# A mixture-of-experts block: the second block of token rows is turned only when the next pass has it, and one weight chunk is copied ahead of a table load

## The edit

The count `x_turned` and its companions `xT` and `xT_hi` become one for each block. On TensorE the second block of the next pass is turned only if the next pass has over 128 rows, which TensorE reads into a register there; ScalarE's copy and VectorE's split of that block stand under the same condition, and the other branch only counts on. ScalarE reads the next pass's rows after the body and no longer before it. In one-block passes `high(p, 4)` stands ahead of the tiny sigmoid `warm`, at which the sigmoid table is loaded. The first two blocks, before the loop, are turned as before.

```diff
             def turn(n, b):
                 pe.wait_ge(s(f"x{b}"), 16 * n + 16)
-                pe.wait_ge(s("xT"), PB * n + b + 1)
+                pe.wait_ge(s("xT0"), n + b + 1)
+                if b == 0:
+                    pe.wait_ge(s("xT1"), n + 1)
                 for k in range(KD):
                     ins = nc.tensor.transpose(turned[:, k, :], x_rows[:, b, k * P:(k + 1) * P], ident[:, :])
-                ins.then_inc(s("x_turned"), 1)
+                ins.then_inc(s(f"x_turned{b}"), 1)
...
+                def turn_second(p):
+                    rows_next = rows_left(pe, p + 1)
+                    with pe.If(rows_next > P):
+                        turn(p + 1, 1)
+                    with pe.Else():
+                        pe.sem_inc(s("x_turned1"), 1)
+
                 def body_one():
-                    pe.wait_ge(s("xT"), PB * p + 2)
+                    pe.wait_ge(s("xT0"), p + 2)
...
                     down_raw(p, 2)
-                    turn(p + 1, 1)
+                    turn_second(p)
                     down_raw(p, 3)
...
                     down(p, 2, 2)
-                    turn(p + 1, 1)
+                    turn_second(p)
                     down(p, 3, 2)
...
+                    high(p, 4)
                     nc.scalar.activation(warm[:, :], ident[:, 0:1], ACT.Sigmoid).then_inc(s("warm"), 1)
-                    high(p, 4)
                     for j in range(G1):
...
                     y_out(blocks, 0)
-                    high_x(p + 1, 1)
+                    if last:
+                        act.sem_inc(s("xT_hi1"), 1)
+                    else:
+                        with act.If(rows_next > P):
+                            high_x(p + 1, 1)
+                        with act.Else():
+                            act.sem_inc(s("xT_hi1"), 1)
...
                     rows = rows_left(act, p)
-                    rows_next = rows_left(act, p + 1)
                     for big in (False, True):
...
                                 body_one()
+                            rows_next = rows_left(act, p + 1)
...
-                    low_x(p + 1, 1)
+                    if last:
+                        dve.sem_inc(s("xT1"), 1)
+                    else:
+                        with dve.If(rows_next > P):
+                            low_x(p + 1, 1)
+                        with dve.Else():
+                            dve.sem_inc(s("xT1"), 1)
...
-                    pool.wait_ge(s("x_turned"), PB * n + b + 1)
+                    pool.wait_ge(s(f"x_turned{b}"), n + 1)
```

More of the change, by code:

```diff
@@ L1253, in _ @@
             pe.sem_inc(s("done"), C)
-            pe.sem_inc(s("x_turned"), PB)
+            pe.sem_inc(s("x_turned0"), 1)
+            pe.sem_inc(s("x_turned1"), 1)
             pe.sem_inc(s("act_turned"), G1)
@@ L1386, in body_two @@
                 def body_two():
-                    pe.wait_ge(s("xT"), PB * p + PB + 1)
+                    pe.wait_ge(s("xT0"), p + 2)
+                    pe.wait_ge(s("xT1"), p + 2)
                     for c in range(2 * G1):
@@ L1416, in high_x @@
                 m = (P, LAST)[b]
-                act.wait_ge(s("x_turned"), PB * n + PB + b + 1)
-                nc.scalar.activation(xT[:, :, 0, b * P:b * P + m], turned[:, :, 0:m], ACT.Copy).then_inc(s("xT_hi"), 1)
+                act.wait_ge(s(f"x_turned{b}"), n + 2)
+                nc.scalar.activation(xT[:, :, 0, b * P:b * P + m], turned[:, :, 0:m], ACT.Copy
+                                     ).then_inc(s(f"xT_hi{b}"), 1)
             high(0, 0)
@@ L1554, in _ @@
             dve.sem_inc(s("act_rows"), G1)
-            dve.sem_inc(s("xT"), 1)
+            dve.sem_inc(s("xT0"), 1)
+            dve.sem_inc(s("xT1"), 1)
             nc.vector.memset(b1[2 * E_:, :].bitcast(F32), 0.0).then_inc(s("padded"), 1)
@@ L1584, in low_x @@
                 m = (P, LAST)[b]
-                dve.wait_ge(s("xT_hi"), PB * n + b + 1)
+                dve.wait_ge(s(f"xT_hi{b}"), n + 1)
                 nc.vector.tensor_tensor(xT[:, :, 1, b * P:b * P + m], turned[:, :, 0:m],
-                                        xT[:, :, 0, b * P:b * P + m].bitcast(F32), ALU.subtract).then_inc(s("xT"), 1)
+                                        xT[:, :, 0, b * P:b * P + m].bitcast(F32), ALU.subtract).then_inc(s(f"xT{b}"), 1)
             select(0)
```

## The computation

```python
def expert_block(args):
    xb, e = args
    h = xb @ w1[e] + b1[e]                       # 1024 -> 2048
    glu = jnp.minimum(h[..., ::2], SWIGLU_LIMIT)
    lin = jnp.clip(h[..., 1::2], -SWIGLU_LIMIT, SWIGLU_LIMIT)
    act = glu * jax.nn.sigmoid(SWIGLU_ALPHA * glu) * (lin + 1.0)
    return act @ w2[e] + b2[e]                   # 1024 -> 1024
```

## Baseline

| what | value |
|---|---|
| time, median of 3 runs | 2620.97 us (2616.98 to 2627.48) |
| profiled execution: its own time / its span | 2626.09 us / 2624.4 us |
| busy: TensorE (PE), its weight loads (PEld), VectorE, ScalarE | 93%, 75%, 64%, 52% |
| table loads at the start of a one-block pass (L1454) / a two-block pass (L1493) | 19 / 13 |
| transposes of token rows (L1262) in the whole program | 528, eight to a block, 66 blocks |
| TensorE's wait at L1270 for `act_in` (L1620), 900 to 2300 us | 19.2 us in 15 waits, longest 1.7 us |
| ScalarE's idle time before `high` (L1413), by what ended it | TensorE: 156.4 us of 165.3 us; no DMA named |

### One profiled run, no edit

How to read it: one execution, slowest core, us unless ns; L and a number is a source line. 1 busy time by engine, 2 the same in 40 slices (tenths; PEclk the granted TensorE clock), 3 DMA queues, 4 the chain that set the end, 5 groups by cost and what they waited for, 6 DMA issues and landing times. The chain is left out here.

```text
span 2624.4 us, 38731 instructions
## 1 busy us (share of the span) xinstructions
PE 2444.4 (93%) x12202; PEld 1974.1 (75%) x12203; DVE 1687.3 (64%) x2611; ACT 1370.7 (52%) x1843; POOL 287.7 (11%) x359
## 2 busy tenths in 40 slices
PE   6899999998974999999999999999999999999598
PEld 5566677776863777879887878789788998897476
DVE  6465553344355787776777776776667667766386
ACT  3344444444213566655656656665556555656342
POOL 1111111010141000000000000000000000000144
PEclk9999999998976999999999999999999999999799
DMA  4054434415738999876969966986769666768943
GB/s 125 9 183 145 144 98 145 137 38 181 194 70 235 321 359 346 315 250 214 354 219 348 328 244 222 348 291 220 264 216 347 220 217 225 252 220 306 342 156 125
DMA packets 331655, 588.51 MB, mean 224 GB/s; under 512 B 17496, under 2 KB 106072, under 8 KB 331520
## 3 DMA queue, kind: packets, MB, share of 16 engines
q1 hardware_dynamic: 306016, 506.53, 55.9%
q0 software_dynamic: 16192, 47.11, 5.7%
q10 hardware_dynamic: 9376, 33.95, 3.8%
HBM read 500.98 MB, written 86.56 MB: 224 GB/s over the span
## 5 line engine op out<-in xcount | busy, mean ns | idle before, releaser
L1549 DVE TENSOR_TENSOR e_lo<-raw,e_hi 128x2048 fp32r<-128x2048 f32 x346 | 791.0, 2287 | 191.9 <-ACT e_hi L1413 188.8
L1413 ACT ACTIVATE e_hi<-raw 128x2048 fp32r<-128x2048 f32 x346 | 657.8, 1911 | 203.9 <-PE e_prod L1351 91.3
L1311 PE MATMUL e_prod<-e_xT,e_hi 128*128 128x448 f32 x1456 | 486.5, 385 | 1.7 <-ACT e_y L1440 1.7
L1313 PE MATMUL e_prod<-e_xT,e_lo 128*128 128x224 f32 x1664 | 410.6, 267 | 0.0
L1289 PE MATMUL e_prod<-e_hi,e_xT 128*128 128x512 f32 x1216 | 396.1, 397 | 0.0
L1313 PEld LDWEIGHTS e_prod<-e_xT,e_lo 128*128 128x128 f32 x1664 | 326.8, 196 | 6.0 <-issue 2.1
L1311 PEld LDWEIGHTS e_prod<-e_xT,e_hi 128*128 128x128 f32 x1456 | 283.5, 195 | 22.0 <-ACT e_y L1440 5.0
L1289 PEld LDWEIGHTS e_prod<-e_hi,e_xT 128*128 128x128 f32 x1216 | 230.0, 189 | 54.4 <-issue 1.9
L1289 PE MATMUL e_prod<-e_lo,e_xT 128*128 128x512 f32 x608 | 241.4, 397 | 0.0
L1351 PE MATMUL e_prod<-e_hi,e_act_hi 128*128 128x512 f32 x568 | 229.8, 405 | 0.0
L1351 PE MATMUL e_prod<-e_lo,e_act_hi 128*128 128x512 f32 x568 | 224.1, 395 | 0.0
(11 more groups left out here) (341 smaller groups left out, 3856.2 us busy)
## 6 DMA issues: line engine op xcount, KB each, us to landing
raw<-in_w_e_dram SPq DMA_DIRECT2D x388, 1024.0 KB, 9.7
scratch_y<-m_zeros SPq DMA_DIRECT2D x23, 2048.0 KB, 10.5
scratch_y<-e_y ACTq DMA_DIRECT2D x32, 512.0 KB, 8.2
m_w_raw<-in_w_in_dram SPq DMA_DIRECT2D x24, 512.0 KB, 4.4
scratch_y<-e_y ACTq DMA_DIRECT2D x13, 384.0 KB, 9.5
raw<-in_x_dram SPq DMA_DIRECT2D x8, 512.0 KB, 4.0
m_w_raw<-in_w_out_dram SPq DMA_DIRECT2D x8, 512.0 KB, 4.8
m_kT<-in_x_dram SPq DMA_DIRECT2D x8, 512.0 KB, 5.7
```

Of the source, the lines that this page charges most:

```text
L1311: nc.tensor.matmul(out[:, :, 0:BR], w_hi[:, k, cols], xT[:, kk, :, :], start=kk == 0, stop=False)
L1313: ins = nc.tensor.matmul(out[:, 1, 0:BR], w_lo[:, k, cols], xT[:, kk, 0, :], start=False, stop=False)
L1413: nc.scalar.activation(hi[c % (AHEAD + 1)][:, :, :], raw[c % RAW][:, :, :], ACT.Copy).then_inc(s("hi"), 1)
L1549: nc.vector.tensor_tensor(lo[slot][:, :, :], raw[c % RAW][:, :, :], hi[slot][:, :, :].bitcast(F32), ALU.subtract).then_inc(s("lo"), 1)
```

## Expected

TensorE was taken to set the pace, lacking mostly one wait for the first activation, with weights close behind. Summed: 2621 - 40 (23 turns, 17 wait) + 9 + 2 = 2592 us, between 2574 and 2613.

## Timing with the edit

Run time went down by 0.90%.

| | before | after |
|---|---|---|
| median of the runs, us | 2621.99 (2616.98 to 2627.48) | 2601.32 (2594.14 to 2602.81) |
| ratio | 1 | 0.9910, 95% interval 0.9892 to 0.9928 |
| profiled execution: time / span, us | 2626.09 / 2624.4 | 2594.14 / 2592.4 |
| TensorE, weight loads, VectorE, ScalarE, busy us | 2444.4, 1974.1, 1687.3, 1370.7 | 2423.9, 1949.8, 1670.8, 1381.8 |

The kernel became 20.7 us faster by the medians. The traced execution of after is the fastest of its four and that of before is 4 us above its median, so lengths read from traces show a larger gain than the medians do. Of the four engine rows, ScalarE alone works longer than before, although it makes 19 copies fewer.

What follows compares the result with a forecast made beforehand.

Steps and rivals of the forecast that it cites:

- TensorE sets the pace in one-block passes: In a run of one-block passes TensorE is busy 39.06 of 40 us; the DMA share is 0.97 at 352 GB/s.
- A skipped turn: Between third and fourth down chunk, eight transposes go when the next pass has one block: 1.20 us each, 23 us.
- The copy of chunk 4, ahead of the table load: At a one-block pass's start, split and first activation begin 1.4 us earlier, just in time: 17 of 19.2 us waiting go.
- 9 us given back: In the one long run of some eight one-block passes, weight transfers take back 8 x 1.1 = 9 us.
- A register read and a branch on TensorE in every pass: In the middle of the down projection: 2 us added; if they empty the queue, 32 at 1.7 us cost 54 us.

## Review

### Why the total came out near the forecast and most of its terms did not

The time fell from 2621.99 to 2601.32 us, where 2592 us was predicted. The main cause of the gain is two things of about the same size: 19 second-block turns (eight transposes each) left out, which alone gave 14.4 us, and ScalarE's read of the next pass's rows moved from ahead of the body to behind it, which alone gave 12.1 us. The third thing, the copy of chunk 4 put ahead of the tiny sigmoid at which the table is loaded, cost time: alone it made the kernel 13.1 us slower, and with it undone the changed kernel has a ratio of 0.9876 to the one before, against 0.9910 with it.

- *TensorE sets the pace in one-block passes, with the weight transfers close behind.* Held. TensorE is busy 37.25 and 37.94 of 38 us in two windows there after the change, and each of the single edits shows in its waits or in its work, and in the time.
- *A skipped turn takes 1.20 us off TensorE, 19 of them 23 us.* The mechanism was right, the size was not: 0.87 to 0.90 us each, 17 us. The 1.20 us ran from the first weight load of the transposes to the first weight load of the next chunk. The loads of that chunk then came closer together than usual (two in 0.30 us, where 0.43 us apart is their pace), so part of it was made up at once. Measured over the whole stretch, from the third down chunk to the next pass, it is 7.55 less 6.66, 0.89 us.
- *The copy of chunk 4, ahead of the table load, starts 1.4 us earlier and ends TensorE's wait for the first activation: 17 us.* This step failed. In every trace the first activation of the one-block body has a load ahead of it, whether that is the sigmoid or the copy; with the swap the copy got one, and the sigmoid a second. That is 38 loads where there were 19. The copy's start after the first load moved from 1.40 to 1.29 us only, while the copies behind it began 4.94 us after that load where they had begun 3.51 us after it. VectorE's splits slid with them, and TensorE waited for the second activation too. With the swap alone its matmuls' wait for the activations, 21.4 us between 822 and 2440 us of the trace of the kernel before, stayed at 22.0 us.
- *What did end the wait.* With only the register read moved, that wait fell to 4.8 us; with only the turns left out it was 19.6 us. ScalarE's gap ahead of the load became 1.0 us shorter on average (in one pass it fell from 3.45 to 2.27 us), and one-block passes shrank by as much. The prediction's sum passed over this line of the diff, and got nearly its gain under the name of another.
- *9 us given back, because a pass of 37.5 us would need 375 GB/s of weights and the fullest stretch showed 365.* Not seen at that size. One-block passes never got to 37.5 us: with the swap undone those followed by another took 38.36 us on average, and the longest row of one-block passes is six, not eight. In that kernel the DMA moved 373 GB/s at a share of 1.04 in a 38 us window, so 365 was no limit. The weights did come closer: ScalarE waited 2.0 us in all for them before, 10.8 us with the swap undone and 19.7 us with the read alone. In the traces the gains of the read alone (20.8 us) and of the turns alone (16.6 us) add up to 37.4 us, and both together, without the swap, took 35.8 us off; by the medians 12.1 and 14.4 us add up to 26.5 us, and both together took 30.7 us. So the runs show no loss between them that holds in both.
- *A register read and a branch on TensorE in every pass: 2 us, or 54 us if they empty its queue.* Neither. Two-block passes that keep the turn and have the new branch took 65.85 us where they had taken 65.83 us, and where the turn is left out the weight loads on either side of the branch stay 0.43 us apart.

So it was luck that the sum came near. The turns were overrated by some 6 us, at least most of a give-back of 9 us did not show, and 17 us were credited to an edit that costs 9 to 13 us, made good by one of 12 us or more that was not in the sum.

The Trainium skill, "ScalarE: Activation LUTs", section "Table sets: the hidden batching unit", says that cheap functions such as the copy are in every set, and that the compiler puts a load before every activation that needs one. By the first half a copy at the head of the body should need none; the trace shows that it got one, in each of the 19 one-block passes, while the copies elsewhere in the pass have none. Why the compiler puts it there was not tried.

### What to carry to other kernels

Before an activation is moved ahead of the one that loads a table, look at where the compiled program puts the load: at the head of a branch in a loop, as here, it can go with whatever comes first, and then the move buys a second load. When a short wait repeats in every pass, list all that stands ahead of it on that engine, register reads and branches too, and credit each line of a diff on its own. What it is worth to leave out a few instructions is read over a stretch long enough that those behind them are back at their usual pace, not to the first instruction behind them.

### What the runs showed of the hardware

- One register read from the table costs ScalarE 1.0 us at the start of a one-block pass, where it stands idle for it (the gaps ahead of the load, 65.1 us over 19 passes, were 45.7 us with the read moved). Behind the body the same read adds 0.6 us to ScalarE's gap ahead of the next copy (0.20 us before, 0.82 us then) and nothing that shows to the pass. The same read and a branch on TensorE, in the middle of the down projection, left nothing that shows (65.83 and 65.85 us to a pass).
- A table load ahead of a copy and a second one behind it took 1.28 us each, with next to nothing on top of the second: it began 0.02 us after the copy's end (1380.16 + 1.92, then 1382.10), and the sigmoid 0.01 us after the load's. The copies behind them came 1.43 us later in all (4.94 less 3.51). The Trainium skill, "ScalarE: Activation LUTs", section "What ACT_TABLE_LOAD costs", gives 1283 ns for the load, which the trace shows, and about 1380 ns of drain with every switch, which does not appear at the second load; whether the gap ahead of the first, 2.32 us, holds some of it cannot be told from these runs. For the second load the measurement decides.
